# The first feed-forward part in seven block products, with its conditioning sums and norm sums laid out anew

### Which function is being tuned?

```
mod = silu(c) @ ada_w + ada_b                 # 9 x 1024 per sequence: shift, scale, gate x 3
h = rmsnorm(x, ffn1_norm) * (1 + sc1) + sh1
x = x + 0.5 * g1 * ((silu(h @ wg1) * (h @ wu1)) @ wd1)      # first feed-forward part
h = rmsnorm(x, mix_norm) * (1 + sc2) + sh2
x = x + g2 * token_mixing(h, w_in, ...)                     # window and latent attention, w_out
h = rmsnorm(x, ffn2_norm) * (1 + sc3) + sh3
x = x + 0.5 * g3 * ((silu(h @ wg2) * (h @ wu2)) @ wd2)      # second feed-forward part
y = rmsnorm(x, final_norm)
```

### Which lines change?

The first part runs through the same functions as the second (an index f tells them apart; rounds count from 0 to 43). Its 48 later conditioning columns are summed in 16 turns of three, in rounds 1 to 8 and 12 to 19 of its 22, over 384 columns to an operation. Squares for the norm before the mixing are made in the last round (first strip) and behind it. The mixing weights are loaded from the end of the last round's block products on, input weights first, and their first use waits piece by piece.

```diff
+        def ada_sum(dve, R, h, k):
+            per = (3, 3, 2)[k % 3]
+            dve.wait_ge(ada_r_landed[k % 3], ada_turn_no(R, h) * (16 * per) + 16 * (k // 3 + 1))
+            dve.wait_ge(ada_chain, ada_at(R, h, k))
+            for s in range(2):
+                acc_, w, c = ada_acc[:, s, :], ada_ring(k % 3), silu_c[:, k, s:s + 1]
+                if k == 0:
+                    mm = dve.tensor_scalar(acc_, w, c, None, ALU.mult)
+                else:
+                    mm = dve.scalar_tensor_tensor(out=acc_, in0=w, scalar=c, in1=acc_, op0=ALU.mult, op1=ALU.add)
+            mm.then_inc(ada_chain, 1)
...
-            apply_dve_first(dve, 0)
-            apply_dve_first(dve, 1)
-            dve.wait_ge(ada_used, used_by(5))
-            apply_dve_first(dve, 2)
+            op_x_dve(dve, 0, B11)
+            op_x_dve(dve, 0, B21)
+            op_x_dve(dve, 0, B12)
+            op_t_dve(dve, 0, T1)
+            op_x_dve(dve, 0, B22)
+            op_lo_dve(dve, 0, B11)
+            op_t_dve(dve, 0, T2)
+            op_t_dve(dve, 0, T4)
+            op_lo_dve(dve, 0, B21)
...
-        def mix_weight_loads(sp):
-
-            sp.wait_ge(ffn_steps, gu_step(0, NPAIR - 1, 3, NCH - 1))
-            for i, (src, raw_, _, _) in enumerate(mix_pieces):
+        def mix_weight_loads(sp, pieces):
+
+            if pieces[0] == 0:
+                sp.wait_ge(part_added, (2 * NR - 1) * 5 + 5)
+                sp.wait_ge(st_steps, st_at(2 * NR - 1, 2 * PN))
+            else:
+                sp.wait_ge(st_steps, st_at(2 * NR - 1, SN))
+            for i in pieces:
+                src, raw_ = mix_pieces[i][0:2]
                 sp.dma_start(raw_, src).then_inc(mw_landed[i // 2], 16)
...
         def mix_pool(pool):
+            mix_weight_lo(pool, (0, 1))
+            pool_x(pool, 0)
+            mix_weight_lo(pool, (2, 3))
+            pool_n(pool, 0)
+            mix_weight_lo(pool, range(4, N_MW))
             pool.wait_ge(gains_landed, 16 * 12)
-            turns(pool, [(pool_m, 2), (pool_x, -1), (pool_z, 1), (pool_ones, 0), (pool_n, -1)])
+            turns(pool, [(pool_m, 2), (pool_x, -1), (pool_z, 1), (pool_ones, 0), (pool_n, -1)], ((pool_x, 0), (pool_n, 0)))
...
         def st_pe(pe, f):
+            def body(R, h, ada=False):
                 for j in range(PN):
+                    st_product(pe, f, R, h, j)
+                    if is_round(R, 0) and j == B11:
+                        ada_turn(pe, 4)
+                        ada_turn(pe, 5)
+                    if is_round(R, 2 * NR) and j in (T1, T2):
+                        sums_pe(pe, 2, NWC - 1, j - T1)
+                    if is_round(R, 2 * NR - 1) and j in (B11, B21, T1, T2):
+                        sums_pe(pe, 1, 0, ((B11, B21, T1, T2).index(j),))
+                st_down(pe, f, R, h, ada)
...
+            if f == 0:
+                st_rounds(act, 0, body)
+                mix_weight_hi(act, (0, 1))
+                act.wait_ge(gate_ready, 2)
+                act_h(act, 0)
+                act_h_hi(act, 0)
+                mix_weight_hi(act, (2, 3))
+                sums_act(act, 1, 1)
+                mix_weight_hi(act, range(4, KD))
+                sums_act(act, 1, 2)
+                mix_weight_hi(act, range(KD, N_MW))
+                root_act(act, 1, 1)
+                root_act(act, 1, 2)
+                return
...
         def st_dve(dve, f):
+            def body(R, h, ada=False):
...
+                for k in range(3) if ada else ():
+                    ada_sum(dve, R, h, k)
...
                 st_add_dve(dve, R, 0)
                 st_hidden_dve(dve, R, 0)
...
+                for k in range(3, 6) if ada else ():
+                    ada_sum(dve, R, h, k)
...
                 for i in range(2 * KD):
+                    st_down_dve(dve, f, R, h, i)
...
+                    if ada and i in (2, 5):
+                        ada_sum(dve, R, h, 6 + i // 5)
+                    if ada and i == 8:
+                        ada_fold(dve, R, h)
...
+        def st_rounds(eng, f, body):
+
+            for h in (2 * f, 2 * f + 1):
                 body(h * NR, h)
+                loop = (h * NR + 1, (h + 1) * NR - (1 if f else 2))
+                with eng.Fori(*loop) as R:
+                    body(R, h, f == 0)
+                for R in range(loop[1], (h + 1) * NR):
+                    body(R, h)
```

More of the change, by code:

```diff
@@ L403, in build @@
[L403 to L511, removed]
-                    pool.tensor_tensor(W_lo[:, n % WS, :], raw[:, n % RS, :], W_hi[:, n % WS, :].bitcast(F32),
-                                       ALU.subtract).then_inc(w_ready, 1)
-            ffn_rounds(pool, f, body)
+        st_steps, STEP0 = ffn_steps, SN
+        unit_hi, UHI0, unit_ready, UNIT0 = w_hi_ready, 0, w_ready, 0
@@ L517, in three_pass, with ada_fold @@
+        def ada_fold(dve, R, h):
+            for s in range(2):
+                dve.wait_ge(ada_chain, ada_at(R, h, KD + 2 * s))
+                dve.transpose(ada_ring(s), ada_acc[:, s, :]).then_inc(ada_chain, 1)
+                dve.wait_ge(ada_chain, ada_at(R, h, KD + 2 * s + 1))
+                dve.tensor_reduce(ada_part[:, :, s, :], ada_ring(s).rearrange("p (r j k) -> p r j k", r=ADA_PER, k=QB),
+                                  AX_X, ALU.add).then_inc(ada_chain, 1)
         def three_pass(pe, out, w_hi, w_lo, m_hi, m_lo, first, last):
@@ L644, in ada_mods @@
-        def ada_mods(dve, it):
-            dve.wait_ge(ada_red, it)
-            out = PS[:, 6, 0:2 * ADA_PER].rearrange("p (j s) -> p j s", s=2)
-            for c in range(NCH):
-                mm = dve.tensor_tensor(mod[:, bass.ds(it * ADA_PER + (ADA_FIRST - ADA_PER), ADA_PER), c],
-                                       out[:, :, int(c * CH >= S_PROMPT)],
-                                       par[:, bass.ds(it * ADA_PER + (ADA_FIRST - ADA_PER), ADA_PER)], ALU.add)
-            mm.then_inc(ada_mod_kept, 1)
@@ L691, in later_mods @@
+                col = bass.ds(ada_turn_no(R, h) * ADA_PER + ADA_FIRST, ADA_PER)
+                mm = dve.tensor_tensor(mod[:, col, c], out[:, :, int(c * CH >= S_PROMPT)], par[:, col], ALU.add)
+            mm.then_inc(ada_mod_kept, 1)
         def later_mods(dve):
-            dve.wait_ge(ada_mod_kept, ADA_ITS)
+            dve.wait_ge(ada_mod_kept, ADA_ITS + 1)
             for b in (1, 2):
@@ L734, in sums_act @@
             for j in range(*span):
-                k = (j + 4) % KD if b == 0 else j
-                if b == 0 and j == 4:
-                    act.wait_ge(x_kept_v, 2 + TPC * (c + 1))
+                k = j
                 if b == 2:
@@ L741, in sums_act @@
                 if b == 1:
-                    whole = c == 0 or c == 1 and j >= 4
-                    act.wait_ge(acc_done, DS + (NPAIR - 1) * NCH * KD + c * KD + (KD if whole else j + 1))
-                    if c > 0:
-                        act.wait_ge(sq_used, (i - 1) * NPP + j // 2 + 3)
+                    act.wait_ge(st_acc, acc_at(NR - 1, 2 * KD) if c == 0 else acc_at(2 * NR - 1, j + 1 if c == 1 else 2 * KD))
+                    if c == 0 and j >= 2:
+                        act.wait_ge(sq_used, i * NPP + j // 2 + 2)
                 elif i < 2 * NCH + NWC - 1 or j < 4:
@@ L758, in root_act @@
             act.wait_ge(sq_used, i * NPP + (NPP + 2))
-            act.activation(rstd_of(i), sum_bank(b), ACT.Sqrt, bias=eps_col[:, 0:1],
+            if b == 1 and c == 0:
+                act.wait_ge(unit_ready, unit_at(2 * NR - 1, 5))
+            act.activation(rstd_of(i), sum_bank(b, c), ACT.Sqrt, bias=eps_col[:, 0:1],
                            scale=1.0 / D).then_inc(root_ready, 1)
@@ L764, in sums_pe @@
             pe.wait_ge(root_ready, i + 1)
-            for p in range(NPP) if half is None else range(2 * half, 2 * half + 2):
+            if b == 1 and c == 0:
+                pe.wait_ge(st_acc, acc_at(2 * NR - 1, KD + 1 - 2 * KD))
+            if b == 1 and c == 1:
+                pe.wait_ge(st_acc, acc_at(2 * NR - 1, KD + 1))
+            for p in range(NPP) if half is None else half if isinstance(half, tuple) else range(2 * half, 2 * half + 2):
                 if b == 1:
                     pe.wait_ge(sq_ready, i * KD + 2 * p + 2)
-                    pe.matmul(sum_bank(b), ones[:, :], sq_slot(i, 2 * p), start=(p == 0), stop=False)
-                    pe.matmul(sum_bank(b), ones[:, :], sq_slot(i, 2 * p + 1), start=False,
+                    pe.matmul(sum_bank(b, c), ones[:, :], sq_slot(i, 2 * p), start=(p == 0), stop=False)
+                    pe.matmul(sum_bank(b, c), ones[:, :], sq_slot(i, 2 * p + 1), start=False,
                               stop=(p == NPP - 1)).then_inc(sq_used, 1)
@@ L772, in sums_pe @@
                 pe.wait_ge(sq_paired, i * NPP + p + 1)
-                pe.matmul(sum_bank(b), ones[:, :], sq_slot(i, 2 * p), start=(p == 0),
+                pe.matmul(sum_bank(b, c), ones[:, :], sq_slot(i, 2 * p), start=(p == 0),
                           stop=(p == NPP - 1)).then_inc(sq_used, 1)
```

(216 more changed lines are left out.)

576 lines of the change are left out of this document (218 added, 358 removed).

### What does the profiler show before the change?

The page is one execution under the profiler, slowest core; times in us unless marked ns, Lnnn a source line. Parts: engine busy times, 40 slices in busy tenths (PEclk is TensorE's granted clock), DMA queues, the critical chain, the costliest instruction groups (busy, mean ns, idle before and its releaser), DMA issues.

```text
span 3127.2 us, 45658 instructions
## 1 busy us (share of the span) xinstructions
PE 3021.6 (97%) x15409; PEld 2611.3 (84%) x15409; DVE 1660.2 (53%) x3003; ACT 1193.2 (38%) x2026; POOL 1357.7 (43%) x760
## 2 busy tenths in 40 slices
PE   7999999999999999997989999989999998999998
PEld 3888888888888877885656667989999998999998
DVE  5576667766772335886543432373433456434435
ACT  6311111111111145775767775453333353333334
POOL 0111111111111143333647666676666666666663
PEclk9999999999999999998999999999999999999999
DMA  7121222212221123556423235432222221222222
GB/s 270 39 69 52 62 58 79 64 58 60 61 69 34 34 82 120 148 140 163 121 58 83 60 90 156 117 87 66 67 80 67 60 74 47 75 67 67 67 80 101
DMA packets 341520, 262.50 MB, mean 84 GB/s; under 512 B 19771, under 2 KB 309934, under 8 KB 341422
## 3 DMA queue, kind: packets, MB, share of 16 engines
q1 hardware_dynamic: 341422, 261.21, 28.4%
HBM read 215.71 MB, written 45.45 MB: 84 GB/s over the span
## 4 chain that ended last, share of the span: by engine, by line
PE 40%; POOL 9%; issue 6%; DVE 4%; ACT 2%; SPq 1%; DMA 0%; DVEq 0%; POOLq 0%; ACTq 0%
POOL XT_r L1968 8%; PE PS L2686 6%; PE PS L2687 6%; PE PS L2688 6%; PE PS L518 6%; PE PS L519 6%; PE PS L520 6%; DVE SL L2335 0%; PE PS L1667 0%; PE PS L773 0%; DVE XT L2178 0%; ACT SLf L2311 0%; DVE SLf L2323 0%; ACT z_sb L1185 0%; POOL W_lo L2117 0%
## 5 line engine op out<-in xcount | busy, mean ns | idle before, releaser
L512 POOL TENSOR_TENSOR W_lo<-raw,W_hi 128x1024 fp32r<-128x1024 f32 x66 | 158.5, 2408 | 958.1 <-ACT W_hi L480 958.1
L518 PE MATMUL PS<-H_hi,W_hi 128*128 128x512 f32 (+1 forms) x1312 | 500.1, 381 | 1.9 <-DVE H_lo L1922 1.4
L519 PE MATMUL PS<-H_lo,W_hi 128*128 128x512 f32 (+1 forms) x1312 | 497.0, 379 | 0.0
L520 PE MATMUL PS<-H_hi,W_lo 128*128 128x512 f32 (+1 forms) x1312 | 496.8, 379 | 0.0
L2424 POOL TENSOR_TENSOR W_lo<-quart,W_hi 128x1024 fp32r<-128x1024 f32 x132 | 323.0, 2455 | 253.8 <-ACT W_hi L2420 253.8
L2686 PE MATMUL PS<-SL,W_hi 128*128 128x384 f32 x1056 | 356.0, 337 | 18.2 <-ACT SLf L2504 8.7
L1968 POOL TENSOR_TENSOR XT_r<-XT,XT_r 128x512 fp32r<-128x512 f32 x224 | 286.8, 1286 | 183.2 <-ACT XT_r L1820 182.7
L2687 PE MATMUL PS<-SL,W_hi 128*128 128x384 f32 x1056 | 355.4, 337 | 0.0
L2688 PE MATMUL PS<-SL,W_lo 128*128 128x384 f32 x1056 | 355.3, 336 | 0.0
L2178 DVE SCALAR_TENSOR_TENSOR XT<-PS,mod,XT 128x384 f32<-128x384 f32 (+1 forms) x480 | 243.4, 534 | 186.0 <-PE PS L520 186.0
L480 ACT ACTIVATE W_hi<-raw 128x1024 fp32r<-128x1024 f32 x66 | 68.6, 1055 | 604.0 <-PE PS L520 604.0
(11 more groups left out here) (298 smaller groups left out, 6286.1 us busy)
## 6 DMA issues: line engine op xcount, KB each, us to landing
ada_r<-in_ada_w SPq DMA_DIRECT2D x192, 128.0 KB, 2.2
quart<-in_ffn_wg SPq DMA_DIRECT2D x88, 256.0 KB, 3.8
quart<-in_ffn_wu SPq DMA_DIRECT2D x88, 256.0 KB, 4.2
down<-in_ffn_wd SPq DMA_DIRECT2D x44, 512.0 KB, 3.6
raw<-in_w_out SPq DMA_DIRECT2D x30, 512.0 KB, 3.7
ada_w_sb<-in_ada_w SPq DMA_DIRECT2D x6, 2048.0 KB, 15.4
raw<-in_ffn_wg SPq DMA_DIRECT2D x22, 512.0 KB, 4.0
raw<-in_ffn_wu SPq DMA_DIRECT2D x22, 512.0 KB, 4.6
```

Source lines behind the costliest of these rows:

```text
L512: pool.tensor_tensor(W_lo[:, n % WS, :], raw[:, n % RS, :], W_hi[:, n % WS, :].bitcast(F32), ALU.subtract).then_inc(w_ready, 1)
L518: pe.matmul(out, w_hi, m_hi, start=first, stop=False)
L519: pe.matmul(out, w_hi, m_lo, start=False, stop=False)
L520: return pe.matmul(out, w_lo, m_hi, start=False, stop=last)
```

### How fast was the old version?

| | |
|---|---|
| measured | 3129.2 us, median of 3 (3128.6 to 3130.84) |
| profiled execution | 3129.02 us, its span 3127.2 us |
| TensorE busy | 3021.6 us, 97% |
| weight loads busy | 2611.3 us, 84% |
| VectorE | 1660.2 us, 53% |
| ScalarE | 1193.2 us, 38% |
| GpSimd | 1357.7 us, 43% |
| granted clock, mean | 0.986 |

### What did the forecast say?

TensorE was taken to set the pace in both feed-forward parts. 3129 - 55 (rounds) + 10 (start) + 15 (seam) + 2 (conditioning sums) = 3101 us; predicted 3102 us, range 3084 to 3122.

### What happened to the run time?

Run time went up by 1.3%.

The changed kernel takes 3169.95 us (median of 4, 3167.7 to 3171.35) against 3128.9 us before, measured beside it: a ratio of 1.0126, 95% interval 1.0113 to 1.0139, so 41 us slower. The forecast was 3102 us.

A forecast was written before the change was run, and what follows sets the result against it.

The forecast's parts named there:

- 12 us of vector work a round: First part, 16 rounds: conditioning sums add about 12 us where VectorE is busy 305 of 700; costing 2 us in all.
- The case that the prediction named as the strongest for a slower kernel: Vector queue, 16 rounds: sums ahead of additions and hidden products hold TensorE 3 us each, 48 us; 3149 us; slower 0.08.
- weight loads set the pace of the block rounds: Block-form feed-forward rounds: a 384-column matmul costs about a weight load, 0.178 us, not three quarters of 0.224 us.
- The rounds: First part: 22 rounds at the second part's 46.76 us, 1029 us, replace 1084 us; gain 55 us.
- The start: Before the first product: TensorE waits for a whole block, about 10 us later than with 512-column strips.
- The seam: Between first part and mixing: late-loaded mixing weights and GpSimd's pieces make the second tile's operand some 15 us later.

### Why was the prediction wrong?

**The main cause.** The change puts the conditioning sums, vector operations with two inputs in SBUF, into rounds in which GpSimd forms weight remainders and block sums two thirds of the time, in operations of 2.4 us. A sum that meets one takes until it ends: 2.33 us in the median for those that read the ring in the tile SLf, where 0.60 is the shortest. Most of the sixteen rounds that carry sums take 50.8 us in place of 45.8, the part's rounds 66 us more than the second part's, and the kernel 3170 us. With each sum replaced by a transpose of the same tile, one input, the kernel took 3105.3 us; with the sums as they are and GpSimd's operations cut to 16 columns, 3106.2 us; without any sums 3101.6 us. So about 65 us is waiting for GpSimd and some 4 the work of the sums.

**The step that failed.** The prediction gave the sums 12 us of vector work a round, a time taken from undisturbed operations, found VectorE busy 305 of 700 us in such rounds, and let it fit at 2 us or so in all. Measured: 27.8 us a round for the sums alone, and 68 us in all. The case that the prediction named as the strongest for a slower kernel had the right place, the sums holding TensorE 3 us in each of 16 rounds, 48 us; a round with sums came out 5.0 us longer, and the 8% given to a slower kernel was too little for what the rows showed. Nor did that case name a reason why the sums should take longer. The trace before had the signs: in the prediction's own rows the same kinds of operations read 605/613/2765 and 1739/2364/3959 ns, and GpSimd was busy 470 of 700 us in the second part against 115 of 800 in the first. That the sums cost nothing in the old first part said nothing about a part in which GpSimd works. Added work has to be priced beside the engine it will run with, not by its shortest instances.

The Trainium skill, page "SBUF — State Buffer", section "Who interferes with whom", says that VectorE and GpSimd share a port pair, that a vector instruction with two SBUF inputs contends with a GpSimd instruction that reads SBUF, and that whoever issues first keeps it for the whole instruction. The traces agree: 603 to 2814 ns for the sums, 16 columns held up to 2442 ns, and one-input transposes at 533 to 582 ns beside a busy GpSimd. The page also counts `tensor_scalar` among the operations that can contend, and here it took 410 to 2560 ns, and 410 to 423 once GpSimd's operations were short.

**A second step that failed, without harm to the sum.** The prediction said that weight loads set the pace of the block rounds, so that a matmul of 384 columns costs 0.178 us and not three quarters of a 512-column one. In steady rounds matmuls of 384 columns start 0.173 us apart, and those of 512 columns in the old part 0.227 apart: three quarters are 0.170. Behind the first part matmuls of 256 columns, each with a weight load of its own, start 0.12 apart:

```profile
1219.29 0.28 PE L435 MATMUL PS<-win_hi,ht_hi 128*128 128x256 f32 x1
1219.41 0.28 PE L436 MATMUL PS<-win_lo,ht_hi 128*128 128x256 f32 x1
```

```profile
1219.41 0.19 PEld L437 LDWEIGHTS PS<-win_hi,ht_lo 128*128 128x128 f32 x1
1219.53 0.19 PEld L435 LDWEIGHTS PS<-win_hi,ht_hi 128*128 128x128 f32 x1
```

The records of the loads overlap one another, so a row of loads that is busy all the time (150.00 of 150 us without sums) does not show that they set the pace. The 0.178 was 700 us over 3928 matmuls, in a stretch that holds the change of phase, where one interval between rounds is 67.0 us and not 45.8. The forecast was not hurt, since it counted whole rounds with that interval among them.

**What held, and how far.** With start, rounds and seam put together, the kernel without sums was forecast, in effect, at 3129 - 55 + 10 + 15 = 3099 us, and it measured 3101.6. Its trace has the first product 9.8 us later than before, the part 57.1 shorter and the stretch behind it 19.8 longer.

- The rounds: taken over from the second part at 45.8 us with one long turn, and without sums the first part's are the same.
- The start: first product 10 us later was forecast, 11.0 measured in the changed kernel, 10.27 of it a wait in which TensorE does nothing before the first block is ready. The wait for a whole block was foreseen, its parts were not. The forecast had three raw blocks of four vector operations ahead of the first product, at 0.61 us each. Four such blocks stand there, and their sixteen operations, 9.8 us at 0.61, take 12.76 + 6.36 = 19.1 us beside GpSimd's remainders and block sums. Most of the start's cost is by this reading the same waiting for GpSimd, and that the number came out is luck in part; no run isolates it.
- The seam: 15 us forecast, 17 measured, and that is in good part luck. The forecast had GpSimd's pieces of the mixing weights delay the second tile. They do end only at 1230.5, where the second tile's work begins on GpSimd, but TensorE waits for that tile's operand 3.7 us in both kernels. What lengthens TensorE's stretch is 6.9 us more of waiting, 6.62 of it for squares of x that ScalarE begins at 1207.32 behind the first tile's work and two weight pieces; sixteen norm-sum matmuls of 0.43 us, 6.9 us, that used to run inside the part; and some 2.7 us at half the clock after the wait. No run isolates these; they are read from the two traces.

### What carries over to other kernels?

Before moving a vector operation with two SBUF inputs into another stage, look at what GpSimd does there: count up to one GpSimd operation for each such operation (2.4 us here, where the sums came to 1.7 in the mean), not its own length. The spread between minimum and median of the same kind of operation in the tile view tells whether it already pays. Where the work must go there, look first for one input per operation or a shorter partner: the same width with one input brought 65 us, a twenty-fourth of the width in fourteen of sixteen operations 54. These runs price the waiting only; none shows the sums made in full with one input.

### What did the runs show that was not expected?

- Fourteen of sixteen sums cut to 16 of 384 columns still left the kernel 14 us above the one without sums (3115.9 against 3101.6), while sixteen full-width one-input operations cost 3.7. The two scaled copies, left at full width, are part of the 14.
- TensorE's clock was low after idling. After the 10.27 us wait at the start the first matmuls come 0.32 us apart, and 0.17 from 91.8 us on; after 6.62 us of waiting behind the part the same is seen. The windows of TensorE alone (length, busy, clock, DMA share, GB/s):

```profile
87.80:91.80 4.00, 3.97 (x13) 0.51 0.00 0
91.80:95.80 4.00, 2.82 (x21) 1.00 0.00 0
1208.60:1213.60 5.00, 5.00 (x6) 0.50 0.39 138
```

A granted clock of 0.5 is the lower of the two levels, 1.2 GHz. Twelve matmuls at the start come 0.32 us apart in place of 0.17, which is some 2 us more, and six norm-sum matmuls behind the part take 5.2 us in place of 2.6. So each of these waits costs 2 to 3 us beyond its own length. The kernel before waited for neither: its conditioning products led straight into the first strip, and behind the part it waited 0.5 us.
